# Channel weights of the first token mixer's norm moved from the row scaling to the split after the transposes

**Trace summary.** The page is one execution under the profiler, slowest core; times in us unless marked ns, Lnnn a source line. Parts: engine busy times, 40 slices in busy tenths (PEclk is TensorE's granted clock), DMA queues, the critical chain, the costliest instruction groups (busy, mean ns, idle before and its releaser), DMA issues.

```text
span 2094.7 us, 32415 instructions
## 1 busy us (share of the span) xinstructions
PE 2023.5 (97%) x9566; PEld 1677.0 (80%) x9566; DVE 1567.1 (75%) x1878; ACT 1362.9 (65%) x1744; POOL 358.0 (17%) x439
## 2 busy tenths in 40 slices
PE   7999999999998999999999989998799999999996
PEld 6888778888877888888888868887688888888883
DVE  4334453336568999999999986867799999999995
ACT  3452244433447888888888874325588888888884
POOL 1000000000022222222232200001322222222220
PEclk9999999999999999999999989998799999999998
DMA  7232213332459999999999984233889999999996
GB/s 286 92 99 71 82 61 122 102 100 102 160 148 342 357 380 380 388 385 372 383 376 386 393 319 148 91 150 131 275 331 375 382 378 380 376 379 390 392 374 259
DMA packets 166952, 560.15 MB, mean 267 GB/s; under 512 B 31552, under 2 KB 32800, under 8 KB 164848
## 3 DMA queue, kind: packets, MB, share of 16 engines
q1 hardware_dynamic: 138960, 510.72, 64.7%
q0 software_dynamic: 25488, 39.57, 5.5%
q10 hardware_dynamic: 2448, 9.14, 1.3%
HBM read 541.94 MB, written 51.97 MB: 284 GB/s over the span
## 4 chain that ended last, share of the span: by engine, by line
PE 87%; DVE 5%; DMA 5%; ACT 1%; issue 1%; POOL 1%; SPq 0%; POOLq 0%; DVEq 0%; ACTq 0%
PE bank L619 27%; PE bank L621 26%; PE bank L620 26%; PE bank L850 3%; PE bank L699 1%; PE bank L888 1%; DVE big L1428 1%; DMA big<-in_w_up 1%; PE bank L688 1%; DVE big L1678 1%; DVE bank L1674 1%; DMA raw<-in_w_down 1%; DMA big<-normed,metas 1%; PE bank L738 1%; DMA big<-y_rows 1%
## 5 line engine op out<-in xcount | busy, mean ns | idle before, releaser
L619 PE MATMUL bank<-w_hi,a_hi 128*128 128x512 f32 x1944 | 773.1, 398 | 5.1 <-DVE a_lo L1420 2.8
L621 PE MATMUL bank<-w_hi,a_lo 128*128 128x512 f32 x1944 | 760.5, 391 | 0.0
L620 PE MATMUL bank<-w_lo,a_hi 128*128 128x512 f32 x1944 | 758.4, 390 | 0.0
L1420 DVE TENSOR_TENSOR w_lo<-raw,w_hi 128x1024 fp32r<-128x1024 f32 x372 | 454.2, 1225 | 353.4 <-ACT w_hi L1025 328.9
L1025 ACT ACTIVATE w_hi<-raw 128x1024 fp32r<-128x1024 f32 x372 | 392.8, 1060 | 458.2 <-PE bank L621 435.3
L1420 DVE TENSOR_TENSOR w_lo<-big,w_hi 128x1024 fp32r<-128x1024 f32 x530 | 620.1, 1219 | 29.3 <-ACT w_hi L1025 23.7
L1025 ACT ACTIVATE w_hi<-big 128x1024 fp32r<-128x1024 f32 x530 | 549.2, 1063 | 107.1 <-PE bank L621 106.9
L619 PEld LDWEIGHTS bank<-w_hi,a_hi 128*128 128x128 f32 x1944 | 367.1, 189 | 79.5 <-issue 4.2
L621 PEld LDWEIGHTS bank<-w_hi,a_lo 128*128 128x128 f32 x1944 | 366.0, 188 | 79.2
L620 PEld LDWEIGHTS bank<-w_lo,a_hi 128*128 128x128 f32 x1944 | 366.9, 189 | 72.6
L1420 DVE TENSOR_TENSOR a_lo<-bank,a_hi 128x512 fp32r<-128x512 f32 x227 | 147.7, 683 | 39.2 <-ACT a_hi L1025 39.2
(11 more groups left out here) (199 smaller groups left out, 1707.0 us busy)
## 6 DMA issues: line engine op xcount, KB each, us to landing
big<-in_w_gate SPq DMA_DIRECT2D x260, 512.0 KB, 5.3
big<-in_w_up SPq DMA_DIRECT2D x254, 512.0 KB, 5.7
raw<-in_w_down SPq DMA_DIRECT2D x244, 512.0 KB, 5.7
raw<-in_a_w_in SPq DMA_DIRECT2D x64, 512.0 KB, 3.9
raw<-in_a_w_out SPq DMA_DIRECT2D x32, 512.0 KB, 3.3
big<-y_rows SPq DMA_DIRECT2D x12, 1024.0 KB, 7.4
big<-in_w_down SPq DMA_DIRECT2D x16, 512.0 KB, 7.9
raw<-in_b_w_in SPq DMA_DIRECT2D x16, 512.0 KB, 5.0
```

The lines of the kernel that those rows point to most:

```text
L619: pe.matmul(dst, left_hi, right_hi, start=first, stop=False)
L620: pe.matmul(dst, left_hi, right_lo, start=False, stop=False)
L621: return pe.matmul(dst, left_lo, right_hi, start=False, stop=last)
L1420: return nc.vector.tensor_tensor(dst, src, f32(hi), ALU.subtract)
```

**Starting point.**

- median of the runs: 2100.34 us
- span of the profiled execution: 2094.7 us
- PE (TensorE matmul) busy: 2023.5 us, 97% of the span
- DVE (VectorE) busy: 1567.1 us, 75%
- ACT (ScalarE) busy: 1362.9 us, 65%
- share of TensorE in the chain that ended last: 87%
- PE busy in the first 10 us, and from 10 to 12 us: 0.00 us, 0.94 us
- DVE `a_lo` from a PSUM bank, 128x512, before 560 us (16 of them): 679 ns each
- DMA of `gain`, 512 KB, issued at 1.39 us beside the four tiles of `x` (512 KB each): 8.0 us to landing
- matmul of 512 columns in the products, start to start: 0.23 us

**Reference program.**

```python
def rmsnorm(x, g):
    y = x * lax.rsqrt(jnp.mean(x * x, axis=-1, keepdims=True) + EPS)
    return y * g

h = rmsnorm(x, norm_mix_g[0])                       # (1024, 1024)
z = gelu(h @ w_in + b_in)                           # (1024, 4096)
u, v = split(z, 2)
v = rmsnorm(v, g_v)                                 # then a 128x128 mix of positions per head
x = x + (u * (mix(v) + b)) @ w_out
```

**Modification.** In both halves of the first mixer (norm numbers 0 and 1, `n < HALVES`) VectorE multiplies a row tile by the inverse root alone. The weights are read as eight rows of 128, transposed once on TensorE, and stand as one column per bank (`mix_gain`). The split after the transposes multiplies by that column on both engines. The first half's roots on ScalarE follow their own square instead of the next tile's. The broadcast load of 512 KB is replaced by a load of eight rows. The other norms are as before.

```diff
+        mix_gain, gain_rows = gain[:, 0:KC], gain[0:KC, P:2 * P]
...
             pe.wait_ge(g.consts, 16)
+            pe.wait_ge(g.gain_first, 16)
+            pe.transpose(bank[7][:, 0:KC], gain_rows, ident[0:KC, 0:KC]).then_inc(g.gain_first, 1)
...
             def transposed(n):                       # ScalarE
                 for k in range(KC):
                     act.wait_ge(g.t_full, n * KC + k + 1)
-                    copy(a_hi[:, k, :], bank[k][:, :]).then_inc(g.t_hi, 1)
+                    if n < HALVES:
+                        nc.scalar.activation(a_hi[:, k, :], bank[k][:, :], ACT.Copy, scale=mix_gain[:, k:k + 1]).then_inc(g.t_hi, 1)
+                    else:
+                        copy(a_hi[:, k, :], bank[k][:, :]).then_inc(g.t_hi, 1)
...
+            act.dma_start(gain_rows, A["norm_mix_g"][0].rearrange("(k p) -> k p", p=P)).then_inc(g.gain_first, 16)
             act.dma_start(cf[:, :], A["c_float"]).then_inc(g.consts, 16)
-            act.dma_start(gain[:, :], A["norm_mix_g"][0].partition_broadcast(P)).then_inc(g.gain_first, 16)
...
-            norm(0, 0, 0, lambda t: act.wait_ge(g.rows_in[t], 16))
+            for t in range(HT):
+                act.wait_ge(g.rows_in[t], 16)
+                square(0, 0, t)
+                root(0, t)
+            act.wait_ge(g.gain_first, 18)
...
             def norm(n, h, base):                    # VectorE
                 for t in range(HT):
-                    normed_tile(n, h, base, t)
+                    inverse(n, t)
+                    dve.wait_ge(g.rstd, HT * n + t + 1)
+                    nc.vector.tensor_scalar(hn[h][:, t, :], x_res[:, base + t, :], rstd[:, t:t + 1], None, ALU.mult).then_inc(g.hn, 1)
...
             def transposed(n):                       # VectorE
                 for k in range(KC):
                     dve.wait_ge(g.t_hi, n * KC + k + 1)
-                    lo_of(a_lo[:, k, :], bank[k][:, :], a_hi[:, k, :]).then_inc(g.t_lo, 1)
+                    if n < HALVES:
+                        nc.vector.scalar_tensor_tensor(a_lo[:, k, :], bank[k][:, :], mix_gain[:, k:k + 1], f32(a_hi[:, k, :]),
+                                                       ALU.mult, ALU.subtract).then_inc(g.t_lo, 1)
+                    else:
+                        lo_of(a_lo[:, k, :], bank[k][:, :], a_hi[:, k, :]).then_inc(g.t_lo, 1)
...
+            dve.wait_ge(g.gain_first, 17)
+            nc.vector.tensor_copy(mix_gain, bank[7][:, 0:KC]).then_inc(g.gain_first, 1)
+            dve.wait_ge(g.gain_first, 18)
             dve.sem_inc(s.ev_dve, BANKS)
-            dve.wait_ge(g.gain_first, 16)
             norm(0, 0, 0)
```

**Outcome.** The kernel needs nearly the same time, 0.18% less.

| | before | after |
|---|---|---|
| median of 20 runs each | 2097.35 us (2095.06 to 2102.54) | 2093.8 us (2091.3 to 2096.95) |
| ratio | | 0.9982, 95% interval 0.9975 to 0.9988 |
| span of the profiled execution | 2094.7 us | 2095.3 us |
| PE, DVE, ACT busy | 2023.5, 1567.1, 1362.9 us | 2023.6, 1563.9, 1363.9 us |

The kernel is 3.55 us faster by the medians, 3.8 us by the ratio. The two profiled spans don't show it. In the changed kernel's runs a core's span reads 1.6 to 1.7 us less than the device time of the same execution; by this the profiled execution of before took an estimated 2096.35 us, 1.0 us under its median, and that of after took 2096.95 us, 3.15 us over its own and the slowest of its 20. The gain has to be looked for at points of the timeline.

What follows compares the result with a forecast made beforehand. TensorE, busy 97% of the span, was taken as the bound, so only its two waits for the first mixer's input could pay: 2.2 + 1.8 - 0.2 = 3.8 us, giving 2096.5 us, range 2092.5 to 2100.5.

Steps and rivals of the forecast that it cites:

- Only the two waits for the mixer's input can pay: Whole kernel: TensorE is busy 97% of the span, so only the start and the change of halves can gain.
- 2.2 us at the start: Start of first half: shorter scalings end near 14.2 us, last tile perhaps some tenths sooner without the broadcast; 2.2 us gained.
- Each root behind its square brings the scaling forward: Start of first half: with this order the last root ends near 13.2 us and the scaling near 14.2.
- 1.8 us at the change of halves: Change of halves: with 0.64 us scalings VectorE starts the additions near 298.9 us; first product 1.8 us sooner.
- 0.1 us per half for the longer splits: Splits after the transposes: 0.74 us against 0.68, about the pace of a bank's matmuls; 0.1 us charged per half.
- Later stages pass an earlier start on: After the first mixer: nothing later differs, and TensorE-bound stages keep the gained time.
- The slower side: Splits at 0.95 us cost 2 us per half, start loads no sooner, lower clock later: 2107 us; slower, chance 0.04.

Runs made afterwards that it cites:

- as changed, again: The changed kernel run once more with nothing altered, for a second trace and time: median 2091.55 us against 2096.01 of before, 0.9977 (0.9968 to 0.9987).

**Why the prediction was right, and where its parts were off.**

The forecast was 2096.5 us, 3.8 us under the measured time then at hand, within 0.3%. Measured were 3.55 us by the medians, 0.9982 (0.9975 to 0.9988), and 0.9977 in a second comparison. **The main cause**: the products of the first mixer start sooner, at the start because a broadcast load of 512 KB is gone and the scaling is shorter (first product at 16.33 instead of 18.96 us), and at the change of halves because VectorE leaves four shorter scalings sooner (1.26 us more). Both were shown by undoing them. That the sum met the gain to within 0.3 us is in part luck: the start was put too low (2.2 against 2.63 us in the first trace) and the change of halves, net of the splits ahead of it, too high (1.7 against 1.26), and the two misses cancel.

- **Only the two waits for the mixer's input can pay.** It held. PE busy was 2023.5 and 2023.6 us; what changed was where it starts.
- **2.2 us at the start, from the scalings, with the loads worth "some tenths".** The sum was near (2.63 us in the first trace, 3.4 in the second), the terms were not; this is the step that was mis-sized. The loads were worth far more than tenths: the last square of a row tile started 2.5 us sooner (9.53 for 12.02). With the broadcast load put back, and all else as changed, it started at 12.78 us and the first product at 17.39, 1.6 us sooner than before; from the last square to the first product that is 4.61 us instead of 6.94, so with the rows as late as before the scalings do give about what was forecast (2.33 us). With the load gone but the scalings long again the square started at 9.66 and the product at 15.86, 3.1 us sooner. With both it is 2.6 to 3.5 us. So each part alone gives much, and they don't add, since the next limit takes the rest. The forecast let the last scaling end at 14.2 us with only the last tile's transposes behind it; it ended at 11.99, 4.4 us sooner than before, but all of TensorE's 32 transposes ended only at 15.33, as they wait for the identity matrix among the constants. Its landing had moved from 5.5 to 7.3 us with the new order of issue; with the constants issued first the transposes began at 7.77 instead of 9.09 and the product started at 14.41.
- **Each root behind its square brings the scaling forward.** It did nothing measurable for the first product: with the old order put back alone it started at 14.89 us, against 15.50 to 16.33 with the new one, and the kernel took 2091.57 us against 2091.55.
- **1.8 us at the change of halves.** Right in mechanism, too large: with the long scalings alone put back there, the interval between the first products of the two halves grew from 287.50 to 288.91 us, so the short ones give 1.41 us. Against the kernel before (288.76) the interval shrank by 1.26, as the longer splits take the rest. I had put 0.64 us for a scaling of 1024 elements, half of the 2048-element row, where it takes 0.75; and the last two roots come together, so that two inversions and scalings, 296.80 - 295.07 = 1.73 us, still stand between them and the additions.
- **0.1 us per half for the longer splits.** Right for the first half. The estimate of 0.74 us was measured at 742 ns. From the first product to the last low part of the operand of the mixer's output product (`y_lo`) in that half it is 272.60 instead of 272.52 us, and from the first addition to the first product of the second half 7.03 instead of 6.97. In the second half the same stretch took 280.39 us before and between 279.79 and 281.44 in five traces of the changed kernel and its variants, so 0.1 us can't be read there.
- **Later stages pass an earlier start on.** They do on the whole, though not in every execution. The table has the lead at the second half's first product over the one trace of before (307.72 us), and the gain of the medians over before in the same session:

| kernel | lead at the second half | gain of the medians |
|---|---|---|
| broadcast load put back | 2.83 us | 1.99 us |
| as changed, first | 3.89 us | 3.55 us |
| as changed, again | 4.67 us | 4.46 us |
| old order of the roots | 5.32 us | 4.44 us |
| constants first | 5.79 us | 4.63 us |

Lead and gain go up together at first, but from 4.67 to 5.79 us of lead the gain grows by 0.17 us, less than the intervals can tell apart, and all leads hang on one trace of before.

In the first trace after, the lead was 3.1 us when the expert rows were first gathered (617.24 against 620.37 us), still 2.8 at a later gather (660.06 against 662.82), and gone at the first scatter, 671.0 against 670.1; in the second trace the scatter came at 665.9. With the broadcast load put back it was gone there too (671.6), with the constants first it was not (664.2). ScalarE had to wait for a block of down-projection weights until 660.59 us in the first trace after, 660.94 before and 652.62 in the second trace after, in a stretch where the DMA share is near 1; on this block only 0.35 us of the lead was left. The granted clock took part too, but alike in both traces after: from 640 to 655 and from 655 to 670 us it read 0.89 and 0.89 in the first, 0.87 and 0.90 in the second, 1.00 and 0.89 before, means between its 1.2 GHz and its 2.4 GHz level over stretches in which TensorE stood still for 2.6 to 5.3 us at a time. The same kernel kept its lead in the second trace, so the loss belongs to an execution and not to the change; why that load was late was not isolated.
- **The slower side**, splits at 0.95 us and loads that land no sooner, didn't happen: the splits took 742 ns, the slowest row tile of x landed 2.5 us sooner after its issue, and the first weight split started at 10.91 instead of 13.45 us.

A page of the Trainium skill, "VectorE: DVE Perf Modes", section "The perf-mode tier table", has a single-source operation on float32 in SBUF run at twice the rate of one with two tensors, at 1227 against 2293 ns for 2048 elements. The trace is near it for the one kind, 1282 ns for 2048 elements, and has no two-tensor row of that length; at 1024 elements the scaling alone took 754 ns, the product with a column and a second tensor 1285 and a plain two-tensor subtraction (`w_lo`) 1224, ratios of 1.7 and 1.6 and not 2. The two lengths of the short kind show a fixed part: 2048 elements took 1282 ns, 1024 took 754, so 1024 more cost 528 ns, and by an estimate from these two some 226 ns don't shrink. Halving the long row left half of them out.

**What to carry to other kernels.**

When a kernel waits for its first input, list all that has to be there (rows, constants, what else shares the DMA engines) and not only the engine that comes last: here a small operand spread over 128 partitions held up the rows by 2.5 to 3.2 us, and the identity matrix was the next limit. Compare two traces by intervals between fixed points, which here repeated within 0.02 us over six traces of the changed kernel and its variants (287.50 to 287.52), where the same kernel's span was 2088.7 us once and 2095.3 another time. Size a short instruction by two lengths of its kind, not by halving a long one.

**What the hardware showed that I had not expected.**

A load on another queue delayed the rows of x by more than its size alone would give. DMA issues up to 14 us, before, after, and with the broadcast put back (line, KB each, median us to landing):

```profile
x_res<-in_x SPq DMA_DIRECT2D x4, 512.0 KB, 7.8
```
```profile
x_res<-in_x SPq DMA_DIRECT2D x4, 512.0 KB, 5.3
```
```profile
x_res<-in_x SPq DMA_DIRECT2D x4, 512.0 KB, 7.0
big<-in_norm_mix_g ACTq DMA_DIRECT2D x1, 512.0 KB, 10.0
```

The rows are on SyncE's queue and the broadcast on ScalarE's, and still the slowest of the four row tiles landed 9.7 us after issue before, 7.2 after and 10.4 with the broadcast back, so 2.5 and 3.2 us later. At the mean of 305 to 320 GB/s that the three traces moved in their first 14 us, 512 KB take an estimated 1.7 us. The Trainium skill, "DMA: Bandwidth & Descriptors", section "Issuing engines are not separate DMA queues", says that transfers of all engines run on the same 16 DMA engines and interleave; the trace agrees, with those three numbers.

The transposes of the start don't have one pace. In the kernel with the broadcast put back the first 16 took 3.68 us, 0.23 each, and each of the two later groups of 8 took 1.10, 0.14 each, the same instruction at a granted clock that reads 1.00 (the 2.4 GHz level) throughout. In the changed kernel, with the same program in the first half, the 32 took 6.24, 5.45 and 5.59 us in three traces, which is most of the scatter of its first product (16.33, 15.50, 15.55); the second of these three has the long scalings in the second half only. What sets the pace was not isolated. "TensorE: Matmul & The Clock Gate" in the Trainium skill, section "What's actually happening", has an engine that was idle start at 1.2 GHz and rise to 2.4 GHz later. At the start of the program no trace shows it: TensorE did nothing but one matmul of 0.27 us before its first transpose near 9 us, and the granted clock reads 1.00 before and during the transposes. Later in the program one does: in the second trace of the changed kernel TensorE stood still for 5.33 us up to 654.00, and the granted clock read 0.61 from 650 to 655 us and 0.70 from 655 to 660, means between the two levels, before it was back at 1.00.
